# The gates' tanh moved one chunk earlier on ScalarE, ahead of the next weight split

### Which function is being tuned?

```python
def first_block(...):
    ...
    u = rmsnorm(h, mix_norm[l])
    (c_q, c_kv, k_rope, g_q, g_k, g_v, g_b, g_a, g_z,
     gate_mla, gate_gdn) = jnp.split(u @ w_in[l], split_points, axis=-1)
    y_mla = mla(...) @ w_mla_o[l]
    y_gdn = gated_deltanet(...) @ w_gdn_o[l]
    merged = jax.nn.sigmoid(gate_mla) * y_mla + jax.nn.sigmoid(gate_gdn) * y_gdn
    h = h + merged @ w_out[l]
    ...
```

### Which lines change?

In ScalarE's body for the merge chunks, the tanh of the gates is issued at the end of the even chunk's body and no longer in the odd chunk's body behind `next_hi`. Its wait counts one evacuation more in terms of the even chunk's n, which is the same evacuation as before: VectorE's scaling of the same pair's gates. So in ScalarE's order the tanh of a pair now stands before the high part of the following even chunk's weights, where it stood behind it. VectorE's, TensorE's and SyncE's programs are unchanged.

```diff
@@ -1371,9 +1371,10 @@
                 act.wait_ge(gof_rdy, 1)
                 A(GOH[:, :, :], OR[:, :, :], ACT.Copy).then_inc(goh_rdy, 1)
             d1 = turn - (START["mg"] // 2 - 1)
-            if slot == 1:
-                act.wait_ge(evac, n)
+            if slot == 0:
+                act.wait_ge(evac, n + 1)
                 A(TG[:, :, :], TG[:, :, :], ACT.Tanh, scale=0.5).then_inc(tg_rdy, 1)
+            else:
                 act.wait_ge(mf_rdy, d1)
                 k = d1 - 1
                 A(MH[:, k, :], MF[:, 1, :], ACT.Copy).then_inc(mh_rdy, 1)
```

### Where does the old version spend its time?

The page is one execution under the profiler, slowest core; times in us unless marked ns, Lnnn a source line. Parts: engine busy times, 40 slices in busy tenths (PEclk is TensorE's granted clock), DMA queues, the critical chain, the costliest instruction groups (busy, mean ns, idle before and its releaser), DMA issues.

```text
span 1723.6 us, 30735 instructions
## 1 busy us (share of the span) xinstructions
PE 1628.8 (95%) x12895; PEld 1393.5 (81%) x12895; DVE 932.3 (54%) x1438; ACT 577.7 (34%) x856; POOL 18.0 (1%) x35
## 2 busy tenths in 40 slices
PE   6999999999998989989999999999999799969988
PEld 6999999999995668877887888888878577845767
DVE  3655355556496677645444555425556543536772
ACT  4222122223445432234232322212222463226650
POOL 0000000000000000000000000000000000000000
PEclk9999999999999989999999999999999999968999
DMA  6433234322226000002222222232222322320001
GB/s 242 147 126 105 99 135 144 114 96 104 92 76 109 2 2 4 4 14 76 107 97 98 77 94 90 91 124 74 97 84 99 125 82 73 107 83 2 2 20 54
DMA packets 25957, 145.30 MB, mean 84 GB/s; under 512 B 2720, under 2 KB 2992, under 8 KB 15104
## 3 DMA queue, kind: packets, MB, share of 16 engines
q1 hardware_dynamic: 20768, 123.24, 20.2%
q0 software_dynamic: 5088, 20.58, 4.4%
HBM read 138.58 MB, written 5.23 MB: 83 GB/s over the span
## 4 chain that ended last, share of the span: by engine, by line
PE 84%; DVE 10%; ACT 3%; issue 2%; DMA 1%; DVEq 0%; SPq 0%; ACTq 0%
PE PS L498 22%; PE PS L499 22%; PE PS L500 22%; PE PS L763 2%; PE PS L773 2%; PE PS L798 1%; DVE WLO L1476 1%; DVE UMB L1958 1%; PE PS L785 1%; DVE TTT L1987 1%; PE PS L690 1%; PE PS L864 1%; PE PS L880 1%; PE PS L987 1%; PE PS L1057 0%
## 5 line engine op out<-in xcount | busy, mean ns | idle before, releaser
L498 PE MATMUL PS<-UH,WHI 128*128 128x264 f32 (+1 forms) x1640 | 546.8, 333 | 23.0 <-DVE WLO L1476 18.7
L499 PE MATMUL PS<-UH,WLO 128*128 128x264 f32 (+1 forms) x1640 | 543.0, 331 | 0.0
L500 PE MATMUL PS<-UL,WHI 128*128 128x264 f32 (+1 forms) x1640 | 540.6, 330 | 0.0
L498 PEld LDWEIGHTS PS<-UH,WHI 128*128 128x128 f32 x1640 | 310.1, 189 | 58.0 <-DVE WLO L1476 17.9
L499 PEld LDWEIGHTS PS<-UH,WLO 128*128 128x128 f32 x1640 | 310.2, 189 | 31.1 <-issue 1.9
L500 PEld LDWEIGHTS PS<-UL,WHI 128*128 128x128 f32 x1640 | 310.0, 189 | 30.2
L1097 ACT ACTIVATE WHI<-RAW 128x2048 fp32r<-128x2048 f32 (+3 forms) x125 | 212.0, 1697 | 314.9 <-PE PS L500 302.6
L1476 DVE TENSOR_TENSOR WLO<-RAW,WHI 128x2048 fp32r<-128x2048 f32 (+3 forms) x125 | 253.4, 2028 | 107.1 <-ACT WHI L1097 106.5
L498 PE MATMUL PS<-GH,WHI 128*128 128x264 f32 (+1 forms) x528 | 169.7, 321 | 4.6 <-DVE GL L1553 2.9
L499 PE MATMUL PS<-GH,WLO 128*128 128x264 f32 (+1 forms) x528 | 169.3, 321 | 0.0
L500 PE MATMUL PS<-GL,WHI 128*128 128x264 f32 (+1 forms) x528 | 169.0, 320 | 0.0
(11 more groups left out here) (372 smaller groups left out, 2220.8 us busy)
## 6 DMA issues: line engine op xcount, KB each, us to landing
RAW<-in_f1u SPq DMA_DIRECT2D x22, 1024.0 KB, 4.8
RAW<-in_f2u SPq DMA_DIRECT2D x22, 1024.0 KB, 4.8
ADA<-in_ada POOLq DMA_DIRECT2D x24, 512.0 KB, 4.8
RAW<-in_f1d SPq DMA_DIRECT2D x16, 704.0 KB, 4.0
RAW<-in_f2d SPq DMA_DIRECT2D x16, 704.0 KB, 4.1
RAW<-in_wi SPq DMA_DIRECT2D x10, 1024.0 KB, 4.8
RAW<-in_w SPq DMA_DIRECT2D x8, 1024.0 KB, 4.8
RAW<-in_mg SPq DMA_DIRECT2D x8, 1024.0 KB, 4.8
```

Of the source, the lines that this page charges most:

```text
L498: mm(out, WHI[:, slot, c:c + w], hi, start=first, stop=False)
L499: mm(out, WLO[:, slot, c:c + w], hi, start=False, stop=False)
L500: return mm(out, WHI[:, slot, c:c + w], lo, start=False, stop=last)
```

### What were the times without the change?

| | before |
|---|---|
| time, median of 3 runs | 1725.21 us (1724.83 to 1732.44) |
| the profiled execution: its own time / its span | 1725.21 us / 1723.6 us |
| mean granted TensorE clock | 0.977 |
| busy: TensorE matmul / VectorE / ScalarE / GpSimd | 95% / 54% / 34% / 1% |
| the chain that ended last: TensorE / VectorE / ScalarE | 84% / 10% / 3% |
| the gates' tanh (L1376) | 8 of 1.04 us, at 796.7 to 914.1 us |
| the gates' scaling (L2036) | 8 of 1.23 us, at 795.5 to 912.2 us |

### Faster or slower?

New time over old: 1.0058, so slower.

| | before | after |
|---|---|---|
| median of 20 runs each, in turns | 1730.32 us (1724.83 to 1737.61) | 1740.68 us (1732.47 to 1744.89) |
| ratio to before | | 1.0058, 95% interval 1.0045 to 1.0072 |
| span of the profiled execution | 1723.6 us | 1733.7 us |
| mean granted clock in it | 0.977 | 0.977 |

The change costs 0.58%, about 10 us. The median of before in this comparison lies 5 us above the 1725.21 us of its first three runs.

A forecast was written before the change was run, and what follows sets the result against it. TensorE was taken to set the merge stage's pace, any stall lying wholly on the path. Six middle pairs (8.7 us), first pair (1.0) and last pair (1.0) gave 10.7; 1725.2 + 10.7 = 1736 us, range 1732.5 to 1740.

The forecast's parts named there:

- one chain of four steps: Merge stage: scaling, tanh, split and low part run in sequence, so TensorE restarts at about 869.05, not 867.66, 1.4 us lost per pair.
- 1.45 for each of the six middle pairs: Merge stage, middle pairs: TensorE's later restart plus refill costs 1.45 us in each of six, 8.7 us together.
- 1.0 in the first pair: First merge pair: TensorE already starts its second chunk late, 0.94 us idle of 9.00, so the loss was taken as 1.0 us.
- 1.0 in the tail: Last merge pair: VectorE's low part ends 2.2 us later against 1.15 us of idle, moving the next product's release by 1.0 us.
- The sum for a middle pair: Middle merge pair: 862.41 + 1.23 + 1.04 + 1.92 + 2.29, less 0.1, plus about 0.2, put at about 869.05.
- the 0.05 to 0.1 for the refill of TensorE: Middle merge pairs: TensorE loses 0.05 to 0.1 us more per pair to refill after the stall.
- The rival: Merge stage: split and low part speed up to 1.7 and 1.9 us, stall about 0.8 us, time 1731 us; chance of same 0.17.
- No loss of clock from the new gaps: TensorE in the merge stage: gaps of 1.4 us bring no fall, since granted clock stayed 1.00 across a 0.94 us gap.
- The level: Whole kernel: time before the change taken as 1725.2 us, to which the 10.7 us cost was added.

### Why was the prediction wrong in the time and right in the cost?

In the merge stage TensorE multiplies eight pairs of weight chunks. Ahead of it ScalarE rounds each chunk to a high part (the split), and VectorE subtracts to get the low part. When the even chunk of a pair is multiplied, VectorE scales the gates that it gave and ScalarE takes their tanh. The main cause of the 0.58% is that the moved tanh waits for this scaling at the head of ScalarE's queue, with the split of the next even chunk behind it, so that TensorE starts on these weights 1.33 us later than before in a middle pair (6.58 us behind the start of the scaling and not 5.25). The time was missed for another reason, the level that the cost was added to.

- **The cause of the 0.58%: right, and shown.** The forecast was that the tanh, moved ahead of the split of the next weights on ScalarE, makes one chain of four steps that had run two beside two: scaling (1.23 us), tanh (1.06), high part (1.90), low part (2.29). The changed kernel's trace has just this chain, and TensorE's first matmul behind it comes 6.58 us after the scaling began, where it came 5.25 us after it. When the tanh kept its place and size but waited for nothing, the ratio to before was 1.0002 (0.9982 to 1.0021); when it kept its wait but took 0.26 us, a middle pair lost 0.61 us and not 1.40. So the loss is the wait for VectorE's scaling, carried to the head of ScalarE's queue, plus the tanh's own time, less the slack that there was. The Trainium skill, "TensorE: Matmul & The Clock Gate", section "Architectural detail: the array is 16× 32×32, not 1× 128×128", calls ScalarE and VectorE strict FIFO. By that rule a split that is ready can't pass a tanh that waits; the trace agrees: the even chunk was multiplied at about 885.4 us, and the split began at 887.62, behind the tanh.
- **The size: right within half a microsecond.** Forecast were 10.7 us: 1.45 for each of the six middle pairs, 1.0 in the first pair, 1.0 in the tail, from the last scaling to the next stage. Measured in the trace were 1.40, 0.86 and 0.91, 10.2 in all, and 10.4 between the two medians (7.8 to 12.5 by the interval of the ratio). The sum for a middle pair has a slip: its terms, 862.41 + 1.23 + 1.04 + 1.92 + 2.29 less 0.1 plus 0.2, make 868.99 and not about 869.05. Its chain so gives 1.33 us, which is what the first matmul behind the chain came later by; the 0.05 to 0.1 for the refill of TensorE, which none of its rows showed, measured 0.07 in each middle pair. The rival, that the split and the low part run faster when they don't share the time with the other engine's wide work, is refuted: the split took 1.90 us alone against 1.92 beside the scaling, and the low part 2.29 us in both kernels.
- **No loss of clock from the new gaps: right here, with less margin than the words had.** The forecast took this from one gap of 0.94 us at a granted clock of 1.00. In the changed kernel's profiled execution the seven new gaps were 0.65 to 1.17 us long, and the granted clock stayed 1.00. With a second tanh in the chain six of the seven gaps were 2.04 to 2.12 us, and the clock fell to the lower level behind five of these; that kernel took 1.7% more than before, where its chain alone explained 1.0%.
- **The level: wrong, and this is the step that failed.** The prediction added its 10.7 us to 1725.2 us, the median of three runs of the kernel before, and set the range of 1732.5 to 1740 around that sum. But the three runs (1724.83, 1725.21 and 1732.44 us) were a sample of a spread that the kernel has by itself, and two of them were from its lower edge. Over 20 runs in turns with the changed kernel its median was 1730.32 us, and the unchanged kernel run again had 1730.77. 1730.3 + 10.4 is the measured 1740.7, 0.7 us over the top of the range. At an equal mean granted clock of 0.977 the changed kernel took 1732.5 to 1736.3 us, about the 1736 that was forecast; 27 of its 37 executions had a lower one.
- **Where the level comes from: shown for one pair of executions, in the attention of the second layer.** An execution of the unchanged kernel at a mean clock of 0.970 was 5.4 us longer than one at 0.977; its merge stage and its waits there were the same, and TensorE stood at 1.2 GHz from 1540 to 1570 us, where the other had 0.59 to 0.75. Between 1522 and 1572 us it went from 2.65 us ahead of the other to 5.48 behind. The Trainium skill, "TensorE: Matmul & The Clock Gate", section "Part 1: The HAM clock gate (the "warmup" mystery)", says of a kernel's start that the number of matmuls at the lower clock varies between runs of one kernel. These traces show the like in the middle of a kernel: a clock of 0.50 from 1540 to 1570 us in one execution and of 0.59 to 0.75 in the other. What decides for one execution which it gets is open; it wasn't tried.

### What carries over to other kernels?

When an operation is moved ahead of another in an engine's queue, price the wait that it carries and not only its busy time: follow the step behind it to the engine that sets the pace, add up the new chain, and take off the slack that the old order left there. The slack is read from one pair of rows, here, in the kernel before, the end of the low part of the weights at 866.65 us and the matmul at 867.66 that used it. And forecast the difference apart from the level: a median of three runs whose spread is 7.6 us doesn't fix a level to 1 us, so a range for the time needs the spread of the runs before on top of the range for the cost, above all where the waits of an execution leave TensorE at the lower clock for a varying time.

### What did the runs show of the hardware?

- In the kernel with a second tanh in the chain, two gaps of TensorE of the same length, 2.12 us, in the same loop, were followed by a granted clock of 1.00 over the next 4 us once and of 0.60 the other time. A pair of chunks with the fall took 20.5 us and one without 18.95, so one fall cost about 1.6 us. Gaps of 1.1 to 1.2 us in the six middle pairs of the changed kernel brought none.
- A tanh of 1024 elements took 1.04 us directly behind another instruction of ScalarE, and 1.06 us behind a wait. An instruction that follows directly starts about 0.1 us before the end of the one ahead (the tanh ran from 886.66 to 887.72, the split started at 887.62), which is why two tanh in a row cost 0.95 us more than one, and not 1.04.
- TensorE's first matmul behind a gap takes 0.49 us, and the next starts 0.33 us after it, where the spacing is 0.23 in the row.
